# Odd mixer of a two-layer streaming encoder: order changes by strided PSUM reads, one Silu per 128 channels behind an fp32 trip through DRAM, group sums on GpSimd

## The diff under test

- The outputs of Gelu, Sigmoid and the gate, and the residual addition, now all read PSUM with a stride of 8 (or 52) elements and write contiguous rows or natural order in one form; before, odd channel chunks went through the access patterns the other way round. The Sigmoid's buffer is in phase order.
- The scaled fp32 `cd` of eight groups goes to DRAM and comes back as 128 channels on partitions, in place; then one Silu per 128 channels writes bf16 into `X`, which the output product reads. The bf16 trip behind Silu is gone, and `yd_phases` is fp32. Stores are issued by SyncE (part 0) and GpSimd (parts 1 and 2), loads by SyncE and ScalarE.
- Sums over the 32 groups are a tree of additions on GpSimd, with one fp32 matmul behind it; before, two VectorE reductions and two matmuls.
- Orders: five of the `u` products are moved behind the `v` products they stood beside; VectorE's gates no longer begin with the wait for the store of `gv`; six spatial products, three convolutions of part 2 and the sums move; the output product starts with chunks 0 and 1 of tiles 0 and 1, and the last convolution stands behind them; `x` comes back from DRAM one chunk at a time as convolutions finish.

```diff
--- before.py
+++ after.py
...
@@ -49,7 +49,10 @@
 CK_SLOT = (3, 5)
 
 U_JOBS = [("u", cc, t) for cc in range(4) for t in range(5)]
-UV_ORDER = U_JOBS[:5] + [job for j in range(17) for job in [("v", j, 0)] + U_JOBS[5 + j:6 + j]]
+UV_ORDER = U_JOBS[:5]
+for _j in range(17):
+    UV_ORDER += [("v", _j, 0)] + ([] if _j % 3 == 1 and _j < 15 else U_JOBS[len([u for u in UV_ORDER if u[0] == "u"]):][:1])
+UV_ORDER += U_JOBS[len([u for u in UV_ORDER if u[0] == "u"]):]
 CV_SLOT = 9
 
 PH = 8
@@ -80,6 +83,7 @@
     return steps
 
 
+LATE = [(2, 3), (3, 3), (0, 4), (1, 4), (2, 4), (3, 4)]
 STEPS = attn_steps()
 NSTEP = len(STEPS)
 AHEAD = 2
@@ -263,7 +267,7 @@
     tz_d = nc.dram_tensor("toeplitz", [32, 128, CK * 128], BF16, kind="Internal").ap()
     x_d = nc.dram_tensor("x_kept", [128, DC - KEPT, NT], F32, kind="Internal").ap()
     g_d = [nc.dram_tensor(f"g_phases{P}", [512 * PH, PX[P]], BF16, kind="Internal").ap() for P in range(3)]
-    yd_d = [nc.dram_tensor(f"yd_phases{P}", [512 * PH, PW[P]], BF16, kind="Internal").ap() for P in range(3)]
+    yd_d = [nc.dram_tensor(f"yd_phases{P}", [512 * PH, PW[P]], F32, kind="Internal").ap() for P in range(3)]
 
     st = ExitStack()
     with st:
...
@@ -401,15 +404,14 @@
         spare = xT[:, KEPT, :]
         sgb = [spare[:, 416 * b:416 * (b + 1)] for b in range(2)]
         G = [spare[:, 832 + 416 * b:1248 + 416 * b].bitcast(BF16) for b in range(2)]
-        gtail = spare[:, 1664:1784].rearrange("p (c n) -> p c n", c=4)
-        sctx = spare[:, 1784:1912].rearrange("p (c n) -> p c n", c=4)
-        gs32 = spare[:, 1912:1976].rearrange("p (c n) -> p c n", c=4)
+        gtail = spare[:, 1664:1792].rearrange("p (c n) -> p c n", c=4)
...
@@ -421,20 +423,12 @@
                 return cd_last[:, k * w:(k + n) * w].rearrange("p (r k t) -> p r k t", r=1, k=n)
             return xn_f[:, k // 4:(k + n) // 4, 4 * PT0[P]:4 * PT0[P] + 416].rearrange("p r (k t) -> p r k t", k=4)
 
-        def cd_one(P, k):
-            w = PW[P]
-            if P == 2:
-                return cd_last[:, k * w:(k + 1) * w]
-            return xn_f[:, k // 4, 4 * PT0[P] + (k % 4) * w:4 * PT0[P] + (k % 4 + 1) * w]
-
         def yd_part(P, cc):
-            if P == 2:
-                return yd_last[:, cc]
-            return xn[:, cc, 8 * PT0[P]:8 * PT0[P] + 832].rearrange("p (s n) -> p s n", s=PH)
+            return X[:, 8 * cc:8 * cc + 8, PT0[P]:PT0[P] + PW[P]]
 
         def yd_tile(t, cc):
...
@@ -442,6 +436,21 @@
         def phases(ap):
 
             return ap.rearrange("p (n s) -> p s n", s=PH)
+
+        tree = [rstd2[0], rstd2[0], rstd2[1]]
+
+        def yd_out_aps(P, i):
+
+            o, w = cd(P, 8 * i, 8), PW[P]
+            k = o.shape[2]
+            return [(yd_d[P][1024 * i + 128 * k * r:1024 * i + 128 * k * (r + 1), :].rearrange("(k p) t -> p k t", p=128), o[:, r])
+                    for r in range(o.shape[1])]
+
+        def yd_in_aps(P, cc):
+
+            o, w = cd(P, 8 * cc, 8), PW[P]
+            d = yd_d[P][1024 * cc:1024 * (cc + 1), :].rearrange("(p r k) t -> p r k t", p=128, r=o.shape[1])
+            return [(o[:, r], d[:, r]) for r in range(o.shape[1])]
 
         SQ8 = [sq_start, sq_ffn, sq_even, sq_ffn, sq_ffn, sq_odd, sq_ffn]
 
@@ -819,11 +828,11 @@
                     gates(cc, 4)
                     conv(1, 2 * cc, 6)
                     conv(1, 2 * cc + 1, 7)
-                for n in range(8):
-                    spatial(n % 4, 3 + n // 4, (4, 6, 7)[n % 3])
+                    if cc < 2:
+                        spatial(cc, 3, 4)
+                for n, (pr, t) in enumerate(LATE):
+                    spatial(pr, t, (4, 6, 7)[n % 3])
                 sums(1)
-                for u in range(4):
-                    conv(2, u, u)
 
             def spatial(pr, t, b):
                 nch = 4 if t < 4 else 1
@@ -863,10 +872,8 @@
             def sums(P):
                 w = PW[P]
                 take(5, ("mu", P))
-                for hf in range(2):
-                    pe.wait_ge(*of("sum", P, hf))
-                    ins = mm(PS[5][:, 0:w], sumB_f[:], ssum[hf][:, :w], hf == 0, hf == 1)
-                ins.then_inc(*sig("ps5", "s1", P))
+                pe.wait_ge(*of("sum", P))
+                mm(PS[5][:, 0:w], sumB_f[:], tree[P][:, :w], True, True).then_inc(*sig("ps5", "s1", P))
 
             def squares(P, i):
                 w = PW[P]
@@ -896,30 +903,39 @@
                         if t == 0 and c == 0:
                             pe.wait_ge(*of("load", "owo", 4 + k))
                         if c == 0 and t % 2 == 0:
-                            pe.wait_ge(*of("yd in", t // 2, k))
+                            pe.wait_ge(*of("yd", t // 2, k))
                         ins = mm(PS[b][:, :PH * n], wB(("owo", 4 + k))[:, c * 128:(c + 1) * 128], yd_tile(t, k), False, k == 3)
                     ins.then_inc(*sig(f"ps{b}", "py", "yd", c, t))
 
                 count["y"] = 0
-                for t in range(5):
+                for u in range(3):
+                    conv(2, u, u)
+                one(0, 0)
+                one(1, 0)
+                squares(1, 0)
+                squares(1, 1)
+                one(0, 1)
+                one(1, 1)
+                conv(2, 3, 3)
+                squares(1, 2)
+                squares(1, 3)
+                for c in range(2, DC):
+                    one(c, 0)
+                    if c == 4:
+                        sums(2)
+                for c in range(2, DC):
+                    one(c, 1)
+                    if c == 3:
+                        squares(2, 0)
+                        squares(2, 1)
+                    if c == 5:
+                        squares(2, 2)
+                        squares(2, 3)
+                norm_tile(5, 0)
+                for t in range(2, 5):
                     for c in range(DC):
                         one(c, t)
-                        if t == 0 and c == 2:
-                            squares(1, 0)
-                            squares(1, 1)
-                        if t == 0 and c == 4:
-                            squares(1, 2)
-                            squares(1, 3)
-                        if t == 1 and c == 4:
-                            squares(2, 0)
-                            squares(2, 1)
-                        if t == 1 and c == 6:
-                            squares(2, 2)
-                            squares(2, 3)
-                    if t == 0:
-                        sums(2)
-                    if t >= 1:
-                        norm_tile(5, t - 1)
+                    norm_tile(5, t - 1)
                 norm_tile(5, 4)
 
             pe.wait_ge(*of("const", 7))
@@ -1110,10 +1126,7 @@
                         b = 2 + n % 2
                         n += 1
                         act.wait_ge(*of("pu", i, t))
-                        dst, src = uT[:, i, :, t0 // PH:(t0 + m) // PH], phases(PS[b][:, :m])
-                        if i % 2:
-                            dst, src = dst.rearrange("p s n -> p n s"), src.rearrange("p s n -> p n s")
-                        act.activation(out=dst, in_=src, func=AF.Gelu_apprx_tanh).then_inc(*sig("uT", "uT", i, t))
+                        act.activation(out=uT[:, i, :, t0 // PH:(t0 + m) // PH], in_=phases(PS[b][:, :m]), func=AF.Gelu_apprx_tanh).then_inc(*sig("uT", "uT", i, t))
                     else:
                         m = TK[i][1]
                         b = i % 2
@@ -1134,7 +1147,6 @@
 
             def odd_gates():
                 hist = []
-                act.wait_ge(*of("lnb", 16))
                 act.wait_ge(*of("xn", 4, 4, DC - 1))
                 act.wait_ge(*of("x kept", 4))
 
@@ -1145,7 +1157,8 @@
                     act.wait_ge(*of("pgb2", cc, t))
                     if len(hist) > 2:
                         act.wait_ge(*of("gs32" if hist[-3][1] == 4 else "g", *hist[-3][:1 if hist[-3][1] == 4 else 2]))
-                    act.activation(out=sgb[b][:, :m], in_=PS[2 + b][:, :m], func=AF.Sigmoid).then_inc(*sig("sgb", "sgb", cc, t))
+                    act.activation(out=sgb[b][:, :m].rearrange("p (s n) -> p s n", s=PH), in_=phases(PS[2 + b][:, :m]),
+                                   func=AF.Sigmoid).then_inc(*sig("sgb", "sgb", cc, t))
 
                 for cc in range(4):
                     for t in PARTS[0]:
@@ -1162,13 +1175,10 @@
                         square(0, 3)
                 gate(0, 4)
                 deviation(0)
-                silu(0, 0)
-                silu(0, 1)
-                gate(1, 4)
-                gate(2, 4)
-                silu(0, 2)
-                silu(0, 3)
-                gate(3, 4)
+                for cc in range(1, 4):
+                    gate(cc, 4)
+                for cc in range(4):
+                    silu(0, cc)
 
             def mean(P):
                 w = PW[P]
@@ -1192,13 +1202,19 @@
                 act.wait_ge(*of("vln", P))
                 act.activation(out=r, in_=r, func=AF.Exp, scale=-0.5).then_inc(*sig("conv_act", "vrs", P))
 
```

(203 more changed lines are left out.)

2 lines of the change are left out of this document (added).

## What the kernel has to compute

```python
def odd_mixer(h, w_in, ln_g, ln_b, ws, bs, dw, dw_b, cn_g, cn_b, w_out, cconv_ctx):
    z = h @ w_in
    u, vv, ga, gb = jnp.split(z, O_SPLITS, axis=-1)              # 4 x 512 columns
    u = jax.nn.gelu(u)
    vv = layernorm(jax.nn.gelu(vv), ln_g, ln_b)
    yc = u * spatial_gate(vv, ws, bs)                            # causal, chunks of 128 positions
    g = ga * jax.nn.sigmoid(gb)
    cd, new_cconv = causal_dwconv(g, cconv_ctx, dw)              # depthwise, width 31
    yd = jax.nn.silu(layernorm(cd + dw_b, cn_g, cn_b))           # over the 512 channels
    y = jnp.concatenate([yc, yd], axis=-1) @ w_out
    return y, vv, new_cconv
```

## Where the time went without the edit

| | |
|---|---|
| time, median of 3 runs | 2878.62 us (2876.94 to 2880.15) |
| profiled execution: time, span of its slowest core | 2873.01 us, 2871.1 us |
| spans of the 8 cores | 2864.1 to 2871.1 us |
| TensorE matmul busy | 2656.5 us (93%) |
| VectorE, ScalarE, GpSimd busy | 1333.0, 809.7, 238.7 us (46%, 28%, 8%) |
| chain that ended last, by engine | PE 81%, DVE 6%, issue 5%, DMA 3%, ACT 3% |

### Profiler output for the unedited kernel

How to read it: one execution, slowest core, us unless ns; L and a number is a source line. 1 busy time by engine, 2 the same in 40 slices (tenths; PEclk the granted TensorE clock), 3 DMA queues, 4 the chain that set the end, 5 groups by cost and what they waited for, 6 DMA issues and landing times.

```text
span 2871.1 us, 46007 instructions; the slowest of 8 cores (2864.1 to 2871.1 us)
## 1 busy us (share of the span) xinstructions
PE 2656.5 (93%) x15632; PEld 1453.9 (51%) x15676; DVE 1333.0 (46%) x2353; ACT 809.7 (28%) x1551; POOL 238.7 (8%) x348
## 2 busy tenths in 40 slices
PE   5999999888888987999999999999998769999997
PEld 2555555444444442555555555555544535555554
DVE  3233244566675775242342633424567654424326
ACT  4111102331556665201102311011371452010113
POOL 0311210014001000000000000000000110000000
PEclk9999999999999997999999999999999879999999
DMA  6422322153221130213113032132362542131213
GB/s 156 79 44 51 68 38 37 8 61 56 37 46 37 21 45 1 49 22 59 34 23 59 8 56 45 23 53 41 91 156 56 92 110 41 23 60 25 39 30 119
DMA packets 106268, 150.64 MB, mean 52 GB/s; under 512 B 41120, under 2 KB 76800, under 8 KB 106032
## 3 DMA queue, kind: packets, MB, share of 16 engines
q0 software_dynamic: 50656, 92.67, 21.1%
q1 hardware_dynamic: 55392, 55.02, 6.3%
HBM read 202.87 MB, written 33.18 MB: 82 GB/s over the span
## 4 chain that ended last, share of the span: by engine, by line
PE 81%; DVE 6%; issue 5%; DMA 3%; ACT 3%; SPq 1%; DVEq 0%; ACTq 0%; POOL 0%; POOLq 0%
PE ps L506 81%; DVE arena L1447 2%; SPq L1896 1%; DMA yd_phases<-arena 1%; DVE arena L1255 1%; DVE arena L1355 0%; ACT arena L1199 0%; DMA xT<-x_kept 0%; DMA cpc<-arena 0%; DMA xT<-xT_in 0%; DVE xT L1305 0%; DMA yT<-arena 0%; DVE arena L1413 0%; ACT arena L1084 0%; DVE arena L1513 0%
## 5 line engine op out<-in xcount | busy, mean ns | idle before, releaser
L506 PE MATMUL ps<-arena,poolA 128*128 128x416 bf16 (+1 forms) x8320 | 1485.9, 340 | 31.6 <-DVE arena L1364 15.9
L506 PEld LDWEIGHTS ps<-arena,poolA 128*128 128x128 bf16 x8320 | 816.0, 98 | 679.0 <-issue 55.4
L506 PE MATMUL ps<-arena,poolB 128*128 128x416 bf16 (+3 forms) x4456 | 780.4, 332 | 37.6 <-DVE xT L1305 16.6
L1290 DVE TENSOR_TENSOR arena<-ps,arena 128x416 bf16<-128x416 f32 (+1 forms) x440 | 258.7, 588 | 953.9 <-PE ps L506 953.9
L977 ACT ACTIVATE arena<-ps 128x416 bf16<-128x416 f32 (+1 forms) x440 | 226.2, 514 | 1435.1 <-PE ps L506 1435.0
L506 PEld LDWEIGHTS ps<-arena,poolB 128*128 128x128 bf16 (+1 forms) x4456 | 414.7, 98 | 388.7 <-issue 88.1
L1279 DVE SCALAR_TENSOR_TENSOR xT<-ps,xT 128x416 f32<-128x416 f32 (+1 forms) x640 | 375.3, 587 | 206.8 <-PE ps L506 206.5
L506 PE MATMUL ps<-arena 128*128 128x512 bf16 (+8 forms) x1369 | 255.6, 298 | 62.5 <-ACT arena L1184 14.1
L506 PEld LDWEIGHTS ps<-arena 128*128 128x128 bf16 (+2 forms) x1408 | 114.4, 99 | 171.5 <-issue 138.2
L1255 DVE SCALAR_TENSOR_TENSOR arena<-xT,pv_sb,arena 128x416 bf16<-128x416 f32 (+3 forms) x280 | 170.1, 640 | 55.8 <-ACT arena L961 31.9
L1447 DVE TENSOR_REDUCE arena<-ps 128x1 f32<-128x512 f32 (+2 forms) x320 | 174.5, 600 | 19.0 <-PE ps L506 17.5
(11 more groups left out here) (123 smaller groups left out, 901.6 us busy)
## 6 DMA issues: line engine op xcount, KB each, us to landing
poolA<-wgu POOLq DMA_DIRECT2D x88, 512.0 KB, 5.6
poolB<-wd POOLq DMA_DIRECT2D x88, 256.0 KB, 9.5
xT<-xT_in SPq DMA_DIRECT2D x32, 208.0 KB, 10.7
yT<-arena SPq DMA_DIRECT2D x32, 208.0 KB, 2.1
toeplitz<-arena SPq DMA_DIRECT2D x32, 160.0 KB, 5.8
poolA<-ewa POOLq DMA_DIRECT2D x10, 512.0 KB, 9.8
xT<-toeplitz SPq DMA_DIRECT2D x4, 1280.0 KB, 19.3
x_kept<-xT SPq DMA_DIRECT2D x4, 1248.0 KB, 5.2
```

The source lines that it names most:

```text
L506: return pe.matmul(out, lhsT=lhsT, rhs=rhs, start=start, stop=stop, skip_group_check=True)
L1290: dve.tensor_tensor(out=hT[gi % 2][:, fl, t0:t0 + m], in0=PS[2 + b][:, :m], in1=sg[b][:, :m], op=ALU.mult).then_inc(*sig("h", "h", i, f, t))
```

## Forecast, written ahead of the run

The prediction took TensorE to bound the kernel; minus 7, 4.5, 8, 13 and 6 us against plus 4 summed to minus 34.5 us, about 2844 us, range 2826 to 2862, chance of faster 0.93.

## Timing with the edit

The kernel now needs 0.67% less time.

The changed kernel takes 0.9933 of the time of the kernel before (95% interval 0.9912 to 0.9953), about 2861 us against 2880; a second measurement on another chip gave 0.9931 (0.9913 to 0.9948). Executions in which one die ran at a lower clock are left out of both ratios, and there were several.

The account below looks back on a forecast made before the run.

Parts of the forecast that it names:

- TensorE bounds the kernel, and five waits are what counts: Odd mixer: TensorE busy some 233 of 299 us; five waits make up 50.9 us, and which of them go counts.
- A higher clock from fewer stalls: Fewer stalls keep the clock up, 0.77 in the last 57 us before the trips end: minus 6 us.
- The first gate: Wait of 8.4 us for LayerNorm's tail on VectorE and the store of `gv` falls to 1.5 us: minus 7.
- The sums: The 7.5 us wait behind the VectorE reductions becomes a GpSimd tree's tail of about 3 us: minus 4.5.
- The evictions of the convolution: Wait of 10.1 us where per-group Silus hold back Sigmoids; none now stands between gates: minus 8 us.
- Trip of part 0: Part 0's trip through DRAM now ends just before the output product wants it: plus 4 us.
- Front as a whole: Up to the first residual addition: first gate, sums and evictions gained, part 0's trip lost; together 15.5 us gained.
- The tail: Mixer's end: waits of 14.1 us for squares and 10.8 for the trip fall to 5 (with `x`) and 7: minus 13.
- The strongest way to the other side: Rival: fp32 trips fall among returning `x`, each of three parts makes TensorE wait 25 us; 2890 us, chance of slower 0.04.

## Review

### Why the direction was right and the gain just over half of the forecast

The main cause of the measured outcome has two halves. The new orders, access patterns and sums took four waits of TensorE from 42.7 to 6.9 us together (means of the cores: squares, evictions of the convolution, sums, first gate), and the wait for the trip of `yd` took most of that back: it rose from 10.0 to 39.1 us. That a gain is left is owed to one Silu per 128 channels with its overlapped fp32 trip, in place of 32 Silus per part and trips one after another. With these undone, and the four waits still at 6.9 us, TensorE waited 53.3 us for the trip, the stage from the first Gelu to the last residual addition took 279.8 us and the kernel 1.0016 (0.9987 to 1.0045) of the time before; with them 263.1 us and 0.9933. Before, the stage took 284.6 us. Up to 5 us of the difference may be how the old trip was fitted in behind GpSimd's sums, and the new trip alone in the kernel before was not run. The gain is not larger because the end of the mixer is paid in DMA time: there TensorE waited 39.4 us on the slowest core (32.7 as a mean) for the trip of part 1 while the DMA engines moved `x` and weights, at a full share until 2309 us. From there the mean share fell to 0.80 and 0.41, and the last loads still landed only at 2331 us; why is open.

The stage is split below at its first residual addition into front and tail.

- **TensorE bounds the kernel, and five waits are what counts: right in part.** TensorE's waits in the stage fell from 62.5 to 50.6 us (mean of the cores), but the stage by 21.5 us. The other 9.8 us are TensorE's busy time, 221.8 to 212.1 us for 1670 and 1664 matmuls.
- **A higher clock from fewer stalls, 6 us: right in kind, missed in place.** The forecast looked at the last 57 us before the trips end, where the granted clock was 0.77 before (2286 to 2343 us). In the like 57 us after (2276 to 2333 us) it was 0.68, and TensorE stood still for most of them, waiting for the trip. The clock rose in the front: 1.00 and not 0.92 while the gates ran (2165 to 2240 us after, 2168 to 2253 us before). The busy time saved over the whole stage was 9.8 us.
- **The first gate, 7 us: right.** Its wait went from 8.4 to 0.7 us. The moved `u` products and the dropped wait were not run apart.
- **The sums, 4.5 us: about right.** The wait behind VectorE's reductions was 7.5 us, behind GpSimd's tree it is 1.5.
- **The evictions of the convolution, 8 us: right.** 10.1 became 0.8 us, as no run of 16 Silus stands before a Sigmoid any more. Order did this: with the old Silus put back, but behind the Sigmoids, it was 0.8 us too.
- **Trip of part 0, 4 us lost: about right.** TensorE waited 5.7 us for its four Silus on the slowest core, 6.3 as a mean.
- **Front as a whole: 15.5 us forecast from these four, 23.9 measured** (189.9 to 166.0 us up to the first residual addition). The waits of the front fell by 20.1 us, 5.0 of them for the spatial products (7.3 to 2.3 us), which the sum had left out; the other 3.8 us are busy time.
- **The tail, 13 us to be gained, with 7 us left for the trip and 5 for squares and `x`: this step failed, in the term for the trip.** The squares came to 3.9 us, but TensorE waited 32.7 us for part 1 (mean of the cores), and the tail went from 94.6 to 97.0 us. The forecast had the loads of part 1 behind ScalarE's deviation, but priced the trip as overlapped and short, and had the collision with `x` in its rival alone. Its loads took a median of 23.4 us, against 4.4 and 3.4 us for the other parts. This trip now starts together with the returning `x` (5 MB in four copies) and the weights (2.1 MB) and not behind `x`; before, the last of `x` had been issued 10 us ahead of the first store. With 3.7 MB of `x` left out the stage fell by 16.0 us; with the same 3.7 MB only held until the trip was in, by 7.2 us; with the weights held as well, by nothing, and the wait stood at `x`. The trip itself, from first store to last load landed, took 50.3 us, 33.4 with `x` held and 25.1 with the weights held too, and the wait for it 32.7, 15.8 and 7.7 us. So the forecast's 7 us is what this trip costs with little else in flight. The expected gain was lost to contention, and a part of it can be had back by order, not all.
- **The strongest way to the other side** named this collision, but for each of three parts at 25 us. Only part 1 was hit, at 39.4 us on the slowest core, and the front outweighed it. Part 2 cost nothing.
- **The order of issue has a share too.** With the loads of part 1 issued by GpSimd, ahead of the weights, the stage fell by 6.4 us. Whether ScalarE's program or the place before the weights gave that is open.
- **The other parts.** The access patterns alone gave 5.5 us of the stage and 0.9991 (0.9980 to 1.0003) of the time, though a gate product went from 1451 to 590 ns and a Gelu from 1260 to 518 ns: TensorE waited for few of them. Patterns, orders and GpSimd sums together, without the new trip and Silu, shortened the front by 15.0 us and lengthened the tail by 10.3: TensorE reached the trip earlier and waited there.

The Trainium skill, "DMA: Bandwidth & Descriptors", section "Queues, rings and completion order", says that each DMA engine takes the queues it has work for in turn, a packet from each. The trace fits that, though it does not show the turns themselves: the loads of part 1 had ScalarE's queue to themselves, and still took 23.4 us while SyncE's queue carried `x` and GpSimd's the weights.

### What to carry over

A transfer that is short in a quiet stretch is priced with what else will be in flight once the work ahead of it is faster: sum the bytes and look at the DMA share of that stretch, and not only at the landing time of before. Holding other transfers back pays until they are themselves waited for; here 3.7 MB of `x` held gave 7.2 us, and 2.1 MB of weights held besides took it back, though the trip itself went from 50.3 to 33.4 and to 25.1 us. A change of layout or form that halves an engine's instruction is worth only the waits behind that instruction.

### What the hardware showed beside that

Half the bytes did not make the trip shorter. Carried in bf16, the rows of the stores of part 1 are 208 bytes and not 416, at the same number of rows in all and among the same `x`; the stores took 23.4 us from the first issue to the last landing against 18.5 in fp32 (means of the cores), and for 12 us DMA moved 66 to 82 GB/s at a full share. The Trainium skill, "DMA: Bandwidth & Descriptors", section "Specifications", gives 512 bytes as the least transfer for full rate; both rows lie under it, and in this trace the shorter one moved fewer bytes per second. That the length of the row is the cause was not isolated: the bf16 stores also had 1024 rows each and not 512. A store of 1024 rows of 208 bytes in the kernel before, the only one in flight beside `x`, landed in 10.2 us, where four issued together took 19.5.

VectorE's scaling of 128x832 fp32 took 1017 ns before and 1342 ns as a mean after. The slow ones run beside GpSimd's additions, one of which is slow too:

```profile
2233.78 3.48 DVE L1673 TENSOR_TENSOR arena<-arena 128x832 f32<-128x832 f32 x2
2234.78 1.60 POOL L1792 TENSOR_TENSOR arena<-arena 128x416 f32<-128x416 f32 x1 [0.20 <-POOL arena L1792]
2272.44 4.06 DVE L1673 TENSOR_TENSOR arena<-arena 128x832 f32<-128x832 f32 x4 [2.17 <-ACT arena L1203]
```

Two took 3.48 us beside an addition that took 1.60 us and not its usual 1.07; four took 4.06 us where GpSimd had only short ones left. No run took the additions away alone, so this stands as what the trace shows side by side.
